# Constant bf16 products in TensorE's program of a gated recurrence

### Which function is being tuned?

```
def step(S, inp):
    qi, ki, vi, gi = inp
    b = jnp.cumsum(gi, axis=2)
    inter = jnp.einsum('bhtk,bhkv->bhtv', qi * jnp.exp(b), S)
    diff = b[:, :, :, None, :] - b[:, :, None, :, :]
    decay = jnp.exp(jnp.where(causal, diff, -jnp.inf))
    att = jnp.einsum('bhtk,bhtsk,bhsk->bhts', qi, decay, ki)
    intra = jnp.einsum('bhts,bhsv->bhtv', att, vi)
    ...
```

### What was edited?

A helper `idle(count)` in TensorE's program waits as `heads_att` does (`s_ad` at `na - 1`, `na` being the tiles done so far) and issues `count` products of the bf16 identity with 512 columns of the bf16 constant. They go to the first bank of the area that the next tile will write; nothing reads them, and the next tile's products start afresh there. In slot 1 it is called with 20, in each other slot that is a level with 2, ahead of the wait for GpSimd's multiply.

```diff
@@ -977,6 +977,12 @@
                                     second(rhs[part, c, cols], m), start=True, stop=True)
                 ins.then_inc(s_ap, 1)
                 na += 1
+
+            def idle(count):
+
+                pe.wait_ge(s_ad, na - 1)
+                for _ in range(count):
+                    pe.matmul(bank(2 * (na % 2)), e["ident16"], e["start16"][:, 0:512], start=True, stop=True)
 
             def turn_k(t):
                 R = rows(t)
@@ -1065,6 +1071,7 @@
                     ta, tb = HG_GROUPS[g]
                     m = LEVELS[n - 1] if n else 0
                     if n:
+                        idle(20 if k == 1 else 2)
                         pe.wait_ge(s_G, 7 * g + n)
                     for t in range(ta, tb):
                         if t == NT - 1 and m >= DT:
```

### What did one profiled run look like?

One profiled execution on the slowest core, in us unless ns is written; L12 is line 12 of the kernel. 1 busy time (PEld: TensorE's weight loads), 2 busy tenths in 40 slices (PEclk: granted clock), 3 DMA queues, 4 the chain that ended last, 5 costly groups with the idle time before them and its releaser, 6 DMA issues. The chain is left out here.

```text
span 4099.3 us, 50302 instructions
## 1 busy us (share of the span) xinstructions
PE 3781.8 (92%) x18986; PEld 2662.7 (65%) x18986; DVE 2058.0 (50%) x4149; ACT 988.9 (24%) x2026; POOL 1170.6 (29%) x1043
## 2 busy tenths in 40 slices
PE   7999988899988999999889998889999799999996
PEld 4454664454557888888745446545445488888885
DVE  5999555432244333333569996455213443333335
ACT  3311234421122111111242112244112211121212
POOL 3015663312032111222330266433121322221123
PEclk9999957999999999999999998589999899999998
DMA  4101004450112111111021010045420121111101
GB/s 147 62 29 45 6 1 171 165 167 29 54 42 83 41 41 41 41 41 48 3 100 42 31 43 6 6 166 192 140 82 1 52 72 41 41 48 54 41 31 44
DMA packets 143024, 254.99 MB, mean 62 GB/s; under 512 B 24577, under 2 KB 76162, under 8 KB 142594
## 3 DMA queue, kind: packets, MB, share of 16 engines
q1 hardware_dynamic: 130562, 215.00, 15.4%
q0 software_dynamic: 12288, 37.76, 2.7%
HBM read 231.31 MB, written 21.42 MB: 62 GB/s over the span
## 5 line engine op out<-in xcount | busy, mean ns | idle before, releaser
L2474 PE MATMUL ps<-ffn_parts 128*128 128x512 f32 (+1 forms) x3456 | 801.7, 391 | 7.4 <-DVE arena L2604 7.4
L2464 PE MATMUL ps<-ffn_parts 128*128 128x384 f32 (+1 forms) x4608 | 778.4, 329 | 22.2 <-POOL ffn_parts L2549 22.2
L2464 PEld LDWEIGHTS ps<-ffn_parts 128*128 128x128 f32 x4608 | 774.6, 189 | 26.8 <-POOL ffn_parts L2549 22.5
L2474 PEld LDWEIGHTS ps<-ffn_parts 128*128 128x128 f32 (+1 forms) x3456 | 623.4, 182 | 174.6 <-DVE arena L2604 24.2
L2604 DVE TENSOR_TENSOR arena<-arena,ps 128x1024 f32<-128x1024 f32 (+1 forms) x288 | 351.3, 1220 | 342.3 <-PE ps L2474 338.2
L917 PE MATMUL ps<-arena,arena_rest 128*128 128x384 f32 (+1 forms) x1152 | 358.2, 474 | 3.6 <-PEq L449 2.6
L2554 POOL TENSOR_TENSOR ffn_parts<-arena,ffn_parts 128x1024 fp32r<-128x1024 f32 x64 | 153.7, 2401 | 605.1 <-ACT ffn_parts L2508 605.1
L926 PE MATMUL ps<-arena_rest,arena 128*128 128x512 f32 (+3 forms) x864 | 316.9, 524 | 2.4 <-ACT arena_rest L1102 2.4
L917 PEld LDWEIGHTS ps<-arena,arena_rest 128*128 128x128 f32 x1152 | 221.2, 193 | 140.4 <-issue 10.0
L323 DVE TENSOR_SCALAR_CACHE_REDUCE arena_rest<-arena_rest,small 128x384 bf16<-128x384 f32 (+4 forms) x330 | 278.8, 875 | 2.1
L2596 DVE TENSOR_TENSOR arena<-arena 128x384 f32<-128x384 f32 (+1 forms) x96 | 75.6, 813 | 366.9 <-ACT arena L2527 366.9
(11 more groups left out here) (301 smaller groups left out, 4936.5 us busy)
## 6 DMA issues: line engine op xcount, KB each, us to landing
arena_rest<-in_kv SPq DMA_DIRECT2D x128, 256.0 KB
arena<-in_w_down SPq DMA_DIRECT2D x32, 1024.0 KB, 7.6
arena_rest<-in_w_in SPq DMA_DIRECT2D x10, 2048.0 KB, 8.5
ffn_raw<-in_w_up SPq DMA_DIRECT2D x16, 1024.0 KB, 5.9
arena<-in_w_up SPq DMA_DIRECT2D x16, 1024.0 KB, 5.8
out_y_prompt<-arena SPq DMA_DIRECT2D x3, 4096.0 KB, 15.3
arena<-out_y_prompt SPq DMA_DIRECT2D x2, 4096.0 KB, 14.4
arena_rest<-in_mem_kT SPq DMA_DIRECT2D x16, 512.0 KB, 7.0
```

Source lines behind the costliest of these rows:

```text
L2464: ins = pe.matmul(bank(3 * c + b, y - x), w[:, k, :], h[:, k, x:y], start=(k == 0 and h is HH and w is WH), stop=(k == KC - 1 and w is WL))
L2474: ins = pe.matmul(bank(b0 + a)[0:R, :], u[:, c, tcol(t)], d[:, c, 512 * a:512 * a + 512], start=(c == 0 and u is UH and d is DH), stop=(c ...
```

### How long did it take before?

| | us |
|---|---|
| three runs | 4100.41, 4116.72, 4113.9 |
| median | 4113.9 |
| profiled execution | 4101.14 |
| its span | 4099.3 |
| mean granted TensorE clock | 0.941 |
| TensorE busy | 3781.8 (92%) |
| GpSimd busy | 1170.6 (29%) |

### Did it help?

Run time stayed within half a per cent, up by 0.46%.

| | before | changed |
|---|---|---|
| median, six runs each, us | 4112.63 | 4127.95 |
| lowest to highest | 4100.41 to 4116.72 | 4124.05 to 4132.26 |
| profiled span | 4099.3 | 4125.0 |
| TensorE busy in it | 3781.8 | 3827.5 |
| ratio, 95% interval | | 1.0046, 1.0031 to 1.0062 |

The change makes the kernel slower by 0.46%. The prediction said +19 us and 0.47%, 4133 us. The medians differ by 15.3 us, and the time came out at 4128.

A forecast was written before the change was run, and what follows sets the result against it. TensorE, busy 92% of 4099.3 us, runs some 137 us a layer at half clock, partly on the path. 2.4 + 0.1 + 7.2 = 9.7 us a layer, 19.4 in two, gives 4133 us by the median; range 4085 to 4152.

The forecast's parts named there:

- The twenty stand in no wait and delay level 1: Slot 1: twenty products hold level 1 back 4.7 us, making level 3's GpSimd multiply late; 2.4 us a layer taken, bounds 0 and 4.7.
- The clock falls one slot later: Slot 2: TensorE waits some 3 us for VectorE's long product, differences and copy, and the clock falls there.
- It stays down: After its fall the clock remains at half through the stage, so it gives nothing back.
- Twelve pairs hidden, eight paid for, 7.2 us a layer: Waits cover twelve pairs but for 0.1 us; slots 11, 12, 13, 15, 19, 20, 21, 23 pay 8 x 0.9 us.
- Slot 10's wait shrinks from 2.77 to about 1: Sign in the changed profile: idle time before slot 10's first product falls to about 1 us, slot 10 begins 2 to 3 later.
- Rival B: Clock holds through the stage: -19 us a layer, -38 in all, 4076 by the median; chance 0.13.
- The forecast's own range, 8 to 31 us added: Whole kernel 4122 to 4145 us, from a start of 0 to 4.7 us and pairs of 0.8 to 1.0.
- The starting point: Median of the three runs shown, 12.8 us above the profiled execution's 4101.1; it lifts the forecast from 4120.5 to 4133.3.
- The rule of the Trainium skill: Throttled is the default, activity releases it, no idle gaps between bursts; read plainly, it backs the change.

The follow-up runs named there:

- e1_twenty: Kernel before plus only the 20 products ahead of slot 1, no pairs: slots 0 to 23 117.11 and 117.12 us, ratio 1.0009.
- e3_exposed: Kernel before plus pairs in slots 11, 12, 13, 15, 19, 20, 21 and 23 alone: slots 0 to 23 121.78 and 121.37 us, ratio 1.0028.
- e2_pairs: Kernel before plus only the pairs, from slot 2 on, no twenty: slots 0 to 23 121.40 and 121.65 us, ratio 1.0025.
- e5_fit4: Kernel before plus products placed where TensorE waits, four a level from slot 11 on: slots 0 to 23 103.39 and 103.19 us, ratio 0.9956.
- e6_fit2: As e5_fit4, but two instead of four products a level from slot 11 on: slots 0 to 23 109.45 and 111.61 us, ratio 0.9984.
- e7_fit4_half: As e5_fit4, but every added product has 64 of the 128 rows: slots 0 to 23 150.26 and 146.90 us, ratio 1.0158.
- e8_moved: Changed kernel with its twenty ahead of slot 2 instead of slot 1, pairs kept: slots 0 to 23 117.44 and 121.96 us, ratio 1.0029.

### Why was the prediction right, point by point?

- *The twenty stand in no wait and delay level 1.* Right. They took 4.42 us (4.7 predicted), the delay that reached slot 10 was 2.2 and 2.0 us (2.4), and e1_twenty gives 2.1 by itself. That 2.4 is so near is in part luck: by the prediction all of it comes with level 3's multiply, but in e1_twenty slot 3 is 1.6 us late, and the other 0.6 come in slots 4 to 6.
- *The clock falls one slot later.* Right: at 503 instead of 499, in a wait of 3.16 us inside slot 2 ("some 3 us").
- *It stays down.* Right in the second layer. In the first it rose for 6.8 us at slot 9, without a gain, as the next product had to wait for GpSimd (3.04 us).
- *Twelve pairs hidden, eight paid for, 7.2 us a layer.* Right in kind, shown by e3_exposed against e2_pairs. The size was 6.3 and 6.8, and 0.5 of the lower one is the clock's short rise. Pairs on the path cost 0.96 us, and 0.85 ahead of slots 12 and 20, so 0.9 was a good mean. What was too high is slot 15: the pairs of slots 14 and 15 together add 0.29 us in both layers where 0.9 was given, as slot 14's wait for VectorE shrinks from 2.65 to 1.12 us. In e3_exposed it shrinks to 1.97 with no pair of its own, so it covers a part of the pairs ahead of it too.
- *Slot 10's wait shrinks from 2.77 to about 1.* Wrong in both layers: 3.04 us in the first, where the short rise of the clock ended slot 9 earlier, and 1.88 in the second.
- *Rival B's price, -19 us a layer with the clock held.* It was too high: e5_fit4 gives -11.6. Its terms: slots 10 to 15 gave 6.5 us (34.9 to 28.4) and not 9.6, with four products a level where the price had two; with two (e6_fit2) they gave 7.8. Slots 16 to 23 gave 5.5 (36.2 to 30.7) and not 7. The price took 4.8 us a slot there from a window that ends where slot 23 begins; by all eight slots it is 4.5. The tail gave 0.6 to 0.8 where 5 were given to it, and slots 0 to 9 cost 0.4 and not 2.4.
- *The forecast's own range, 8 to 31 us added.* The terms it names don't give it. A start of 0 and pairs of 0.8 make 13 us, a start of 4.7 and pairs of 1.0 make 26; the measured 15.3 lies in both ranges.
- *The starting point.* The 4133 stands on the median of three runs, 4113.9; by six it is 4112.6, which takes 1.3 us off the miss of 5.
- *The rule of the Trainium skill* (TensorE: Matmul & The Clock Gate, Part 1: activity releases the throttle): the runs agree if activity is read as array in use. By the Trainium skill's table alone (no idle gaps between bursts) e7_fit4_half should have been fast; it has no gap for 47.8 us and runs at 0.50 throughout.

### What carries over to other kernels?

Work that is to fill waits must stand at the wait, in the program's order, and long enough to last through it: the same kind of products made this kernel 0.46% slower where the twenty stood in no wait and eight pairs a layer stood on the path at half clock (2.1 and 6.5 us a layer), and 0.44% faster when each wait over 2 us was covered. Where the clock isn't held a filler on the path costs about twice as much (0.54 us a pair at full clock, 0.96 at half); so look in the trace for the one wait that is still open before adding more. Covering waits over 2 us is no guarantee: the clock also fell 1.2 us behind one of 1.50 us (e5_fit4, first layer). And fill with products of full height: the half-height ones of e7_fit4_half kept TensorE busy while the clock stayed at 0.50.

### What did the runs show of the hardware that was not expected?

The dense bf16 run of 20 went at 4.49 us in all, 0.216 us a product and the last one's latency, where the fp32 run of the earlier trace rows gave 0.235. VectorE's long product at the end of slot 1 stops one GpSimd instruction, whichever it is that meets it: L1290 before (2.77 us where the next takes 0.60), L845 now (2.73 where it took 0.53 in slot 0). In one and the same program the two layers lost and found the clock at different slots (e8_moved: 117.4 and 122.0 us), so a stage near that edge is to be read in both layers before a gain is believed.
